# Half-spectrum Fourier transforms, token-major mixer values and scalar query norms in a two-block fp32 network

## The edit

- Mixer values (`hi`, `att_v`): the activations become the stationary operand, 128 tokens at a time, and the weights the moving one, so that the result has tokens on the partitions. It is evacuated straight to where it is used; the transposes and their evacuations are gone.
- Fourier: only 129 of the 256 frequencies are computed in each stage; cosine and sine sums go to separate columns, and VectorE combines them to the two mirrored halves. The rest of the spectrum is read in reverse order.
- Query norms: the sum of squares of a query is taken to one column for each token block, and its reciprocal root multiplies the scores as a scalar of each partition, in the operation that adds the mask. The gain goes into the evacuation. The spread of the query norms over the partitions is gone; queries are rotated from an earlier unit on.
- `turn_probs`, `attend` and `attended` move one unit later; the output projection of the retention waits for its inputs one after the other; the merge ahead of the last projection is reordered on ScalarE and VectorE.

```diff
         side = [[] for _ in units]
-        QK, HI, HG = 16, 40, 60
+        QK, HG = 16, 60
 
...
                 put(QK + c + 2, "root", c // 12)
-        for i, u in enumerate((32, 35, 38, 41, 43, 46, 49, 50, 53, 54, 57, 58)):
-            put(u, "spread", i)
+        for i, u in enumerate((23, 27, 31, 35, 39, 43, 47, 49, 51, 53, 55, 57)):
+            if i >= 6:
+                put(u, "spread", i)
             put(u, "rope", i)
-        for n in range(5):
-            put(HI + 4 * n + 4, "turn", n)
         put(HG, "hsum", 0)
...
             u = HG + 2 + 5 * hh
-            for d, kind in ((0, "scores"), (0, "maxima"), (1, "probs"), (2, "scale"), (3, "turn_probs"), (4, "attend"),
-                            (4, "attended")):
+            for d, kind in ((0, "scores"), (0, "maxima"), (1, "probs"), (2, "scale"), (4, "turn_probs"), (5, "attend"),
+                            (5, "attended")):
                 put(u + d, kind, hh)
...
                         for k in range(ks):
-                            if first and s == 0:
+                            if first and name == "ret_out" and s < 2:
+                                pe.wait_ge(*ready(8 * s + k))
+                            elif first and s == 0:
                                 for w in ready(k):
...
                         one(it)
+
+            def values_mm(s, hi, lo):
+
+                for t in range(2):
+                    o, tok = bank[s][:, t * P:(t + 1) * P], slice(t * P, (t + 1) * P)
+                    for k in range(DC):
+                        pe.matmul(o, hi[:, k, tok], whi[s][:, k, :], start=(k == 0), stop=False)
+                        pe.matmul(o, lo[:, k, tok], whi[s][:, k, :], start=False, stop=False)
+                        mm = pe.matmul(o, hi[:, k, tok], wlo[s][:, k, :], start=False, stop=(k == DC - 1))
+                return mm
 
...
 
+            def half_waves(c):
+
+                return dft[:, c, 0:512].rearrange("p (a b) -> p a b", a=2)[:, :, 0:129]
+
             def do_fourier(a):
...
                         for c in range(2):
-                            mm = pe.matmul(bank[4 + i % 3][:], t_full[:, 2 * g + c, m * P:(m + 1) * P],
-                                           dft[:, c, 0:512], start=(c == 0), stop=(c == 1))
+                            mm = pe.matmul(bank[4 + i % 3][:, 0:258].rearrange("p (a b) -> p a b", a=2),
+                                           t_full[:, 2 * g + c, m * P:(m + 1) * P], half_waves(c), start=(c == 0),
+                                           stop=(c == 1))
                         mm.then_inc(f_a, 1)
...
                         pe.wait_ge(f_lo, j - 3)
-                    n = 0
-                    for c in range(2):
-                        for part in range(2):
-                            mm = pe.matmul(bank[4 + j % 4][:, 0:SEQ],
-                                           four_a[:, 2 * st + c, g, part * SEQ + lc * P:part * SEQ + (lc + 1) * P],
-                                           dft[:, c, 512 * part:512 * part + SEQ], start=(n == 0), stop=(n == 3))
-                            n += 1
+                    for part in range(2):
+                        for c in range(2):
+                            mm = pe.matmul(bank[4 + j % 4][:, SEQ * part:SEQ * part + 129],
+                                           four_a[:, 2 * st + c, g, lc, part, :], half_waves(c)[:, part, :],
+                                           start=(c == 0), stop=(c == 1))
                     mm.then_inc(f_b, 1)
...
                         mm.then_inc(rt["yt"], 1)
-                pe.wait_ge(rt["zlo"], RH)
-                linear("ret_out", lambda s, k: (z_hi[:, 8 * (s % 2) + k, :], z_lo[:, 8 * (s % 2) + k, :]), SEQ)
+                linear("ret_out", lambda s, k: (z_hi[:, 8 * (s % 2) + k, :], z_lo[:, 8 * (s % 2) + k, :]), SEQ,
+                       lambda z: (rt["zlo"], z // 4 + 1))
 
...
                     slot_ready(s, p["first"] + it)
+                    if ph in ("hi", "att_v"):
+                        values_mm(s, xn2_hi, xn2_lo).then_inc(mm_done[s], 1)
+                        return
                     for k in range(p["ks"]):
...
                     pe.wait_ge(att["sq"], 24 * l + c + 1)
-                    row_sum(c % 12, 11, 7, a_sq[c % SLOTS], att["ss"])
-
-                spreads, turns = [12 * l], [10 * l]
-
-                def bank6_free():
-                    if spreads[0]:
-                        pe.wait_ge(att["tk"], spreads[0])
-                    if turns[0]:
-                        pe.wait_ge(att["v"], turns[0])
+                    if c >= 12:
+                        row_sum(c % 12, 11, 7, a_sq[c % SLOTS], att["ss"])
+                        return
+                    for t in range(2):
+                        mm = pe.matmul(bank[7][:, 2 * c + t:2 * c + t + 1], a_sq[c % SLOTS][:, t * P:(t + 1) * P],
+                                       ones[:, 0:1], start=True, stop=True)
+                    mm.then_inc(att["ss"], 1)
+
+                def values_taken(ph):
+
+                    p = phases[f"{ph}{l}"]
+                    for s in range(SLOTS):
+                        pe.wait_ge(bank_free[s], p["first"] + p["rounds"] + 1)
 
                 def spread(i):
-                    pe.wait_ge(att["rr"], 2 * l + i // 6 + 1)
-                    bank6_free()
-                    row_spread(2 * i % 12, 6, 0, a_rr[i // 6])
-                    row_spread(2 * i % 12 + 1, 6, 1, a_rr[i // 6]).then_inc(att["sp"], 1)
-                    spreads[0] += 1
-
-                def turn(i):
-
-                    n = 5 * l + i
-                    pe.wait_ge(att["vf"], 4 * (n + 1))
-                    bank6_free()
-                    if i == 0:
-                        pe.wait_ge(att["rt"], 2 * (l + 1))
-                    for t in range(2):
-                        for s in range(SLOTS):
-                            mm = pe.transpose(bank[6 + t][:, s * P:(s + 1) * P], vfm[:, s, t * P:(t + 1) * P], ident[:])
-                        mm.then_inc(att["vt"], 1)
-                    turns[0] += 2
+                    pe.wait_ge(att["rr"], 2 * (l + 1))
+                    if 6 * l + i - 6:
+                        pe.wait_ge(att["tk"], 6 * l + i - 6)
+                    row_spread(2 * i % 12, 6, 0, a_rr)
+                    row_spread(2 * i % 12 + 1, 6, 1, a_rr).then_inc(att["sp"], 1)
 
                 def scores(hh):
                     n = AH * l + hh
                     if hh == 0:
                         pe.wait_ge(att["rope"], 12 * (l + 1))
-                        pe.wait_ge(att["v"], 10 * (l + 1))
                         pe.wait_ge(hg["oe"], 4 * (l + 1))
...
                         pe.wait_ge(hg["hm"], 4 * (l + 1))
+                        values_taken("att_v")
                     if n:
                         pe.wait_ge(att["olo"], n)
                     for g in range(AG):
-                        pe.matmul(bank[7][:, 0:SEQ], a_v[0][:, g, hh, :], a_pt[:, g * SEQ:(g + 1) * SEQ],
+                        pe.matmul(bank[7][:, 0:SEQ], a_v[:, 0, g, hh, :], a_pt[:, g * SEQ:(g + 1) * SEQ],
                                   start=(g == 0), stop=False)
                     for g in range(AG):
-                        mm = pe.matmul(bank[7][:, P:SEQ], a_v[1][:, g, hh, :],
+                        mm = pe.matmul(bank[7][:, P:SEQ], a_v[:, 1, g, hh, :],
                                        a_pt[:, 768 + g * P:768 + (g + 1) * P], start=False, stop=(g == AG - 1))
...
                 take_dft(3)
+
+                def sines(j):
+                    act.wait_ge(f_b, j + 1)
+                    if j >= 4:
+                        act.wait_ge(f_y, j - 3)
+                    act.copy(four_q[:, j % 4, :], bank[4 + j % 4][:, SEQ:SEQ + 129]).then_inc(f_q, 1)
+                sines(0)
                 for j in range(16):
-                    act.wait_ge(f_b, j + 1)
-                    k, st = j // 2, j % 2
-                    act.copy(xn_hi[:, k, st * SEQ:(st + 1) * SEQ], bank[4 + j % 4][:, 0:SEQ]).then_inc(f_hi, 1)
+                    if j < 15:
+                        sines(j + 1)
+                    act.wait_ge(f_y, j + 1)
+                    c = slice(j % 2 * SEQ, (j % 2 + 1) * SEQ)
+                    act.copy(xn_hi[:, j // 2, c], t_full[:, j // 2, c]).then_inc(f_hi, 1)
                 stream("four")
...
                     act.activation(a_sq[s], bank[s][:, 0:SEQ], ACT.Square).then_inc(att["sq"], 1)
-                    act.copy(a_qk[:, c, :], bank[s][:, 0:SEQ]).then_inc(bank_free[s], 1)
+                    if c < 12:
+                        gain = V_QN + AG * l + c // AH
+                        act.activation(a_qk[:, c, :], bank[s][:, 0:SEQ], ACT.Copy, scale=vec[:, gain:gain + 1])\
+                            .then_inc(bank_free[s], 1)
+                    else:
+                        act.copy(a_qk[:, c, :], bank[s][:, 0:SEQ]).then_inc(bank_free[s], 1)
 
                 def take_values(n0):
                     def evacuate(s, c, r):
```

(149 more changed lines are left out.)

1 line of the change is left out of this document (removed).

## The computation

```python
def fourier_mix(h):                       # first block, layer 0: 4 groups of 256 channels
    f = jnp.fft.fft2(hg, axes=(1, 3), norm="ortho").real
...
# second block, both layers: the mixer
hq, hf, hi, hg, aq, ak, av, ga, gb = jnp.split(h @ w_in[l], split_idx, axis=-1)
v_a = hi.astype(f32).reshape(b, t, HG_HEADS, HG_DV)
o_a = hgrn2_chunk_scan(q_a, k_a, v_a, log_f)          # 8 heads of 128
...
q_b = apply_rope_2(rms(heads(aq)) * qn, cos, sin)     # 3 groups x 4 heads of 128
k_b = apply_rope_2(rms(heads(ak)) * kn, cos, sin)
v_b = heads(av)
for g, (window, dilation) in enumerate(ATT_PATTERNS):
    o_g, lse_g = dilated_window_attention(q_b[g], k_b[g], v_b[g], window, dilation)
...
merged = jax.nn.sigmoid(ga) * y_a + jax.nn.sigmoid(gb) * y_b
x = x + merged @ w_out[l]
```

## The kernel as it stood

| what | value |
|---|---|
| median of 3 runs | 3487.38 us (3486.73 to 3491.89) |
| the profiled execution | 3493.13 us, span 3491.3 us |
| PE busy | 3387.0 us, 97% of the span, 21931 instructions |
| PEld busy | 3068.0 us, 88% |
| DVE busy | 2112.4 us, 61% |
| ACT busy | 1268.8 us, 36% |
| chain that ended last | PE 88%, DVE 5%, ACT 4% |

### Profiler output for the unedited kernel

How to read it: one execution, slowest core, us unless ns; L and a number is a source line. 1 busy time by engine, 2 the same in 40 slices (tenths; PEclk the granted TensorE clock), 3 DMA queues, 4 the chain that set the end, 5 groups by cost and what they waited for, 6 DMA issues and landing times.

```text
span 3491.3 us, 54906 instructions
## 1 busy us (share of the span) xinstructions
PE 3387.0 (97%) x21931; PEld 3068.0 (88%) x21931; DVE 2112.4 (61%) x2504; ACT 1268.8 (36%) x1678; POOL 644.8 (18%) x535
## 2 busy tenths in 40 slices
PE   7999999999999999999999999999999999999999
PEld 4888878888888888879999999988999999998999
DVE  3878736878686545445555457755555556864644
ACT  2222223212321223334444343364534444355443
POOL 2212312212320230003232210000323230000222
PEclk9999999999999999999999999999999999999999
DMA  5655404646364423335656554344665655333664
GB/s 191 205 159 175 143 25 133 197 137 192 108 194 145 124 75 103 97 91 158 183 169 174 172 155 120 104 121 139 172 177 164 181 164 150 111 115 98 174 183 142
DMA packets 862992, 507.85 MB, mean 145 GB/s; under 512 B 15060, under 2 KB 843024, under 8 KB 862800
## 3 DMA queue, kind: packets, MB, share of 16 engines
q1 hardware_dynamic: 862432, 503.74, 49.3%
q0 software_dynamic: 368, 1.38, 0.1%
HBM read 504.01 MB, written 1.05 MB: 145 GB/s over the span
## 4 chain that ended last, share of the span: by engine, by line
PE 88%; DVE 5%; ACT 4%; issue 1%; DMA 1%; POOL 0%; SPq 0%; DVEq 0%; POOLq 0%; ACTq 0%
PE bank L586 26%; PE bank L587 26%; PE bank L588 26%; ACT whi_all L1032 2%; PE bank L955 2%; DVE wlo_all L1280 1%; DVE t_full L1447 1%; PE bank L670 1%; PE bank L809 1%; PE bank L770 1%; PE bank L757 1%; PE bank L859 1%; PE bank L854 1%; PE bank L702 1%; DMA raw<-in_w_branch_a 1%
## 5 line engine op out<-in xcount | busy, mean ns | idle before, releaser
L1280 DVE TENSOR_TENSOR wlo_all<-raw,whi_all 128x1024 fp32r<-128x1024 f32 (+3 forms) x768 | 1013.1, 1320 | 871.2 <-ACT whi_all L1032 870.2
L586 PE MATMUL bank<-xn_hi,whi_all 128*128 128x256 f32 (+1 forms) x4608 | 1477.5, 321 | 18.5 <-DVE xn_lo L1436 10.8
L587 PE MATMUL bank<-xn_lo,whi_all 128*128 128x256 f32 (+1 forms) x4608 | 1446.6, 314 | 0.0
L588 PE MATMUL bank<-xn_hi,wlo_all 128*128 128x256 f32 (+1 forms) x4608 | 1446.1, 314 | 0.0
L1032 ACT CAST whi_all<-raw 128x1024 fp32r<-128x1024 f32 (+3 forms) x768 | 836.7, 1090 | 1021.8 <-PE bank L588 977.7
L586 PEld LDWEIGHTS bank<-xn_hi,whi_all 128*128 128x128 f32 x4608 | 881.6, 191 | 85.6 <-DVE xn_lo L1436 13.1
L588 PEld LDWEIGHTS bank<-xn_hi,wlo_all 128*128 128x128 f32 x4608 | 880.8, 191 | 51.8
L587 PEld LDWEIGHTS bank<-xn_lo,whi_all 128*128 128x128 f32 x4608 | 881.6, 191 | 50.7
L586 PE MATMUL bank<-h_hi,whi_all 128*128 128x256 f32 (+1 forms) x1408 | 456.2, 324 | 1.2 <-POOL h_lo L1808 1.2
L587 PE MATMUL bank<-h_lo,whi_all 128*128 128x256 f32 (+1 forms) x1408 | 454.4, 323 | 0.0
L588 PE MATMUL bank<-h_hi,wlo_all 128*128 128x256 f32 (+1 forms) x1408 | 454.4, 323 | 0.0
(11 more groups left out here) (255 smaller groups left out, 2802.7 us busy)
## 6 DMA issues: line engine op xcount, KB each, us to landing
raw<-in_ffn_w_in SPq DMA_DIRECT2D x176, 512.0 KB, 3.8
raw<-in_w_in SPq DMA_DIRECT2D x168, 512.0 KB, 3.8
ada_w<-in_ada_w SPq DMA_DIRECT2D x128, 512.0 KB, 3.9
raw<-in_ffn_w_gate SPq DMA_DIRECT2D x88, 512.0 KB, 3.9
raw<-in_ffn_w_up SPq DMA_DIRECT2D x88, 512.0 KB, 3.9
raw<-in_ffn_w_down SPq DMA_DIRECT2D x32, 768.0 KB, 5.3
raw<-in_ret_w_in SPq DMA_DIRECT2D x48, 512.0 KB, 3.8
raw<-in_ffn_w_out SPq DMA_DIRECT2D x32, 768.0 KB, 5.5
```

The source lines that it names most:

```text
L586: pe.matmul(o, whi[s][:, k, :], hi, start=(k == 0), stop=False)
L587: pe.matmul(o, whi[s][:, k, :], lo, start=False, stop=False)
L588: return pe.matmul(o, wlo[s][:, k, :], hi, start=False, stop=(k == ks - 1))
L1280: tt(wlo[s][:, 0:ks, :], raw[s][:, 0:ks, :], whi[s][:, 0:ks, :].bitcast(F32), ALU.subtract).then_inc(lo_done[s], 1)
```

## Expected

TensorE, busy 97% of the span, was taken to bound the kernel. The values' +106 us and -42 us from all else summed to +64 us: 3551 us forecast, range 3500 to 3580, slower 0.81.

## On the chip

Change in run time: -0.21%.

The changed kernel takes 3480.85 us (median of 9 runs, 3480.0 to 3486.36) against 3487.89 us before: ratio 0.9979, 95% interval 0.9969 to 0.9989. It is 0.2% faster, where 64 us slower was forecast.

A forecast was written before the change was run, and what follows sets the result against it.

The forecast's parts named there:

- Fourier: Fourier stages: first falls from 27.7 to about 17 us despite doubled evacuations; second from 27.9 to about 20 us, VectorE-paced.
- The values' pace: Mixer value slots: 48 matmuls of 128 columns at 0.115 us each, 5.5 us a slot, +106 us in all.
- The strongest way to the other side: Value slots: fp32r load keeps up, about 0.065 us a matmul; values add only 11 us, time about 3457 us; faster 0.15.
- in both mixers its matmuls follow each other without a gap: Both mixers: TensorE's matmuls run without a gap, so what the change adds to its stream counts in full.
- the transposes and the query spreads: Mixers: 80 transposes of 0.11 us go (9 us), and 24 query spreads of two 0.22 us records (10 us).
- The finer waits: Finer waits of ret_out (retention output projection) and the reordered br_a (merge) give perhaps 5 us together.

## Afterwards

### Why the prediction was wrong

- **What decided the outcome.** Making the mixer's values token by token costs 75 us: with the old values put back, the changed kernel takes 3405.6 us instead of 3480.9 us, and the kernel before with the new values alone takes 3562.1 us instead of 3488.9 us, 73 us more. The rest of the change brings 83 us (3488.9 to 3405.6 us). The two nearly cancel, and 0.2% is left.

- **The values' pace was right, their price a little high.** The prediction said that 48 matmuls of 128 columns a slot would be held up by their weight loads at 0.115 us each, and add 106 us. They came every 0.112 us, and a slot took 5.42 us. An old slot took 2.85 us undisturbed, but 3.03 us among the side work, so the 40 slots add about 96 us. The old values bring back 8 us of transposes and 9 us of waits, and that takes most of the way down to the 75 us. That the moving columns don't set the pace is shown: with half of them moved, the matmuls still came every 0.11 us at the full clock. That the load sets it is argued from this, as no run changed the load. The Trainium skill, "TensorE: Matmul & The Clock Gate", section "LDWEIGHTS (loading the stationary operand)", puts a load at the number of weight columns divided by 1.2 in ns, an estimate of 107 ns for 128 columns. The pace of 112 ns in the traces is close to that, though a load's own record lasts 190 ns there and overlaps the next.

- **The strongest way to the other side, as the prediction named it, did not happen.** It was a load that keeps up with 128 fp32r columns at about 0.065 us. The time came out faster by another way.

- **The step that failed: "in both mixers its matmuls follow each other without a gap".** The prediction took TensorE's 97% of the span for the mixers too, and so priced only instructions that come or go. In each mixer before the change TensorE stood in gaps of over 0.4 us for 19.5 us in all, up to the merge of the two branches ahead of the last projection: for the softmax (8.2 us in the first mixer), for the scan's levels (5.9 us), for the transposed values (3.4 us) and others. After the change the gaps add up to 3.1 us. That is 2 x 16.4 = 33 us that the sum didn't have.

- **Most of the long waits were paid for twice.** After a wait of 3 us TensorE went on at half its clock, with matmuls of 256 columns every 0.21 us instead of 0.12 us. The mixers before had 13.7 and 17.1 us of that up to the merge, 28 us of it with TensorE at work, worth an estimated half, 14 us; the mixers after have none. Together the gaps and the clock are some 47 us. The sum for the mixers had been 106 us for the values less 19 us for the transposes and the query spreads, 87 us, and they lost 32 us. Most of what is left of the 55 us between is the lower price of the values, 96 us instead of 106 us. The Trainium skill, "TensorE: Matmul & The Clock Gate", section "HAM oscillation — how this bites in real kernels", describes a kernel in which waiting throws TensorE back to half rate so that the next work starts cold. The rows of before agree, with a granted clock of 0.50 right behind a 3.1 us wait, but one wait of 2.6 us was followed by the full clock.

- **About half of those 47 us hang on one line of the list.** Turning the probabilities one unit later gives the softmax time to finish. With that alone put back the time was 3503.9 us, 23 us more, and the three waits a layer and 17 us at half the clock were back. The prediction had no price for it. The earlier places of the rotations are worth 5.5 us (3486.3 us with the old ones). The query norms were not put back alone; in the traces their spreads take 9.5 us less in the two mixers, close to the 10 us that the prediction gave them.

- **Fourier was sized too small.** It was put at about 18 us, with the doubled evacuations holding up the first stage and VectorE as the pace of the second. It brought 26.3 us between the marks of the two traces: TensorE's own stream halved in both stages (27.7 to 14.4 us, 27.9 to 14.5 us). In the second stage VectorE's three operations of 0.29, 0.28 and 0.41 us overlap and take 0.82 us, which just fits into the 0.89 us that TensorE needs for a block.

- **The finer waits were sized too small as well.** The retention's output projection and the reordered merges were put at 5 us together; they brought about 5 us each time (5.1, 5.1 and 4.4 us in the marks of the traces, 14.6 us in all). The wait in front of the retention's output projection fell from 4.8 to 0.3 us.

- **The slower slots hid little.** That they make room for the other engines was tested: with the old values back the softmax waits stay at 0.2 us a layer. With the new values alone, beside the waits for the transposes, only the longest wait for the scan's levels (3.6 us) is gone, and some of the half clock with it.

### What to carry to other kernels

A high busy share of the bounding engine over the whole span says little about one stage: read the stage's own waits, and count the stretch at half the clock behind each, before pricing a change of order as nothing. Where activations become the stationary operand in pieces of 128 tokens, the number of weight loads doubles, and here a load and its matmul of 128 moving columns took 0.112 us, nearly as long as one of 256 (0.119 us); the transposes were far cheaper (8 us, and 7 us of waits for them, against 96 us). A change of several parts deserves one run with its dearest part put back: here that kernel is 2.4% faster than before, not 0.2%.

### What was not expected of the hardware

TensorE lost its full clock without being idle. In value slots with 64 moving columns a matmul, loads and matmuls followed each other without a gap, as busy in the records as with 128 columns (91.5 us of loads in 92.1 us, against 90.6 us in 91.5 us), and the granted clock went from 1.0 to 0.5 for 92 us in one piece; with 128 columns at the same pace it stayed at 1.0. At half the clock these matmuls came every 0.213 us instead of 0.112 us, and the kernel with half the columns was 187 us slower than the one with all of them. Why the clock fell is not shown.
